# Moving ScalarE's square of the convolution output within the projection of a streaming encoder

### What is the reference?

```python
def conformer_conv_branch(h, w_in, dw, dw_b, ln_g, ln_b, w_out):
    p = jnp.einsum('bsd,de->bse', h, w_in)
    a, b, z = jnp.split(p, 3, axis=-1)
    u = a * jax.nn.sigmoid(b)
    u = lax.conv_general_dilated(u, dw[:, None, :], window_strides=(1,),
        padding=[(CONV_WIDTH - 1, 0)], feature_group_count=CONV_INNER, ...) + dw_b
    u = layernorm(u, ln_g, ln_b)
    u = jax.nn.silu(u) * jax.nn.silu(z)
    return jnp.einsum('bse,ed->bsd', u, w_out)
```

### What was edited?

For blocks 0 to 4, ScalarE squares v and issues its store behind the next block's first tanh, not in front of it. For block 5 it does so behind the second tanh of block 7, ahead of the third. Blocks 6 and 7 stay where they are.

```diff
                             if c == 0:
                                 history_in(g, e)
                             tanh_b(g, e, c)
+                            if c == 0 and e >= 3:
+                                square_v(g, e - 3)
+                                v_out(g, e - 3)
+                            if c == 1 and e == 7:
+                                square_v(g, 5)
+                                v_out(g, 5)
                         shuffle_u(q, g, e, range(4, 8))
-                        square_v(g, e - 2)
-                        v_out(g, e - 2)
                     history_out(g, 7)
```

### Where does the old version spend its time?

One profiled execution on the slowest core, in us unless ns is written; L12 is line 12 of the kernel. 1 busy time (PEld: TensorE's weight loads), 2 busy tenths in 40 slices (PEclk: granted clock), 3 DMA queues, 4 the chain that ended last, 5 costly groups with the idle time before them and its releaser, 6 DMA issues.

```text
span 1995.8 us, 35127 instructions; the slowest of 8 cores (1982.5 to 1995.8 us)
## 1 busy us (share of the span) xinstructions
PE 1912.6 (96%) x12025; PEld 1069.5 (54%) x12176; DVE 898.1 (45%) x1415; ACT 812.9 (41%) x1377; POOL 656.1 (33%) x492
## 2 busy tenths in 40 slices
PE   5999999989999999999999999999999999999997
PEld 1565445556445556544556644545654455664453
DVE  2334813533742643481352283364248135228335
ACT  4115533312645522553342363552255334236333
POOL 4562140156110069214017411106921401741100
PEclk9999999999999999999999999999999999999999
DMA  9667422557842348752245573324875224553312
GB/s 214 126 142 146 105 49 48 86 118 161 217 95 41 51 93 211 194 147 48 43 72 110 111 226 64 50 41 102 213 198 143 48 43 71 115 123 83 64 28 116
DMA packets 183129, 217.42 MB, mean 109 GB/s; under 512 B 114256, under 2 KB 125648, under 8 KB 179632
## 3 DMA queue, kind: packets, MB, share of 16 engines
q0 software_dynamic: 51888, 116.32, 31.0%
q1 hardware_dynamic: 53504, 72.69, 12.9%
q10 hardware_dynamic: 77568, 26.16, 5.7%
HBM read 238.67 MB, written 38.34 MB: 139 GB/s over the span
## 4 chain that ended last, share of the span: by engine, by line
PE 86%; DMA 4%; DVE 3%; ACTq 3%; issue 2%; ACT 2%; SPq 0%; DVEq 0%
PE ps L475 21%; PE ps L533 21%; PE ps L414 19%; PE ps L489 11%; PE ps L433 6%; PE ps L402 3%; ACTq L359 3%; DMA vd<-creg 2%; PE ps L512 2%; PE ps L450 1%; PE ps L452 1%; DMA wr<-w 1%; DMA creg<-creg 1%; ACT tmp L635 1%; DVE x L823 1%
## 5 line engine op out<-in xcount | busy, mean ns | idle before, releaser
L1028 POOL TENSOR_TENSOR cw<-band,prm_sb 128x2560 bf16<-128x2560 f32 x96 | 451.1, 4721 | 209.3 <-PE ps L433 97.0
L1019 POOL DMA_DIRECT2D wr<-w x308 | 165.7, 544 | 1027.2 <-PE ps L475 413.2
L414 PE MATMUL ps<-slot,wr 128*128 128x512 bf16 (+3 forms) x2258 | 471.3, 364 | 20.8 <-DVE rb L841 8.5
L475 PE MATMUL ps<-slot,wr 128*128 128x512 bf16 (+4 forms) x2258 | 467.6, 356 | 2.6
L414 PEld LDWEIGHTS ps<-slot,wr 128*128 128x128 bf16 x2304 | 225.7, 99 | 245.2 <-issue 41.2
L475 PEld LDWEIGHTS ps<-slot,wr 128*128 128x128 bf16 x2304 | 214.2, 97 | 191.6 <-issue 0.2
L905 DVE SCALAR_TENSOR_TENSOR slot<-ps,bs,slot 128x512 bf16<-128x512 f32 (+2 forms) x144 | 99.9, 695 | 353.6 <-ACT slot L666 320.9
L533 PE MATMUL ps<-vreg,wr 128*128 128x512 bf16 (+3 forms) x1152 | 229.8, 359 | 8.2 <-DVE x L924 6.6
L666 ACT ACTIVATE slot<-ps 128x512 bf16<-128x512 f32 (+4 forms) x288 | 156.7, 549 | 193.9 <-PE ps L475 192.2
L841 DVE SCALAR_TENSOR_TENSOR creg<-tmp,ps 128x512 bf16<-128x512 f32 (+3 forms) x126 | 80.1, 636 | 340.9 <-ACT tmp L635 325.3
L489 PE MATMUL ps<-wr,slot 128*128 128x512 bf16 x1032 | 227.6, 379 | 1.3
(11 more groups left out here) (64 smaller groups left out, 1385.5 us busy)
## 6 DMA issues: line engine op xcount, KB each, us to landing
wr<-w POOLq DMA_DIRECT2D x308, 256.0 KB, 5.5
vd<-creg ACTq DMA_DIRECT2D x48, 352.0 KB, 5.1
vreg<-vd SPq DMA_DIRECT2D x48, 352.0 KB, 4.1
wr<-wps POOLq DMA_DIRECT2D x48, 256.0 KB, 10.9
x<-x POOLq DMA_DIRECT2D x8, 1024.0 KB, 10.9
band<-band SPq DMA_DIRECT2D x48, 160.0 KB, 4.8
creg<-creg SPq DMA_DIRECT2D x168, 45.0 KB, 2.5
creg<-creg ACTq DMA_DIRECT2D x168, 45.0 KB, 2.5
```

The source lines that it names most:

```text
L414: mm = q.matmul(out=o[:, 0:wab(g, c)], lhsT=wr[:, w, k * 128:k * 128 + 128], rhs=hn(g, c)[:, k, lo(g, c):], start=(k == 0), stop=(k == NQ ...
L475: mm = q.matmul(out=o[:, 0:wzo(g, c)], lhsT=wr[:, w, k * 128:k * 128 + 128], rhs=hn(g, c)[:, k, zo(g, c):], start=(k == 0), stop=(k == NQ ...
L1019: q.dma_start(out=wr[:, n % NS, :], in_=piece).then_inc(d_w[n % NS], 16)
L1028: q.tensor_tensor(out=cw[2 * (e % 2) + h].rearrange("r g (c i) -> r g c i", i=P), in0=half_band.rearrange("r (g i) -> r g i", i=P).unsquee ...
```

### What were the times without the change?

| what | value |
|---|---|
| median of 3 runs | 1994.58 us |
| lowest run | 1992.64 us |
| the profiled execution | 1997.39 us |
| its span on the slowest core | 1995.8 us |
| TensorE matmul busy | 1912.6 us (96%) |
| VectorE busy | 898.1 us (45%) |
| ScalarE busy | 812.9 us (41%) |
| square of v (line 673) | 48 times, 1353 ns each |

### Did it help?

New time over old: 0.9917, so faster.

| what | before | after |
|---|---|---|
| median, both kernels run side by side | 1997.96 us | 1985.32 us |
| ratio of the times | | 0.9917, 95% interval 0.9892 to 0.9942 |
| span of the slowest core, profiled execution | 1995.8 us | 1978.4 us |

The change makes the kernel 0.83% faster, about 16.6 us (0.0083 x 1997.96) with an interval of 11.6 to 21.6 us. The median falls only by 12.6 us, because it also counts executions in which a die ran at a lower clock; the ratio leaves those out.

What follows compares the result with a forecast made beforehand. The prediction took TensorE, busy 96% of the span, to bound the kernel. Its terms 7.9 + 1.8 + 2.8 made 12.5 us at most, counted as 11, for a forecast of 1984 us, range 1977 to 1995.

Steps and rivals of the forecast that it cites:

- 7.9 us for the square: Statistics matmuls (line 450): six TensorE waits for the square of block five, 7.9 us in all, should all go.
- 1.8 us for the store: Convolution of block seven (line 433): 1.8 us of eviction waits go where it waited for block five's store, issued 5 us earlier.
- Blocks zero to four, 2.8 us: Fold: the square holds the next tanh perhaps 0.7 us too long; four places of 0.7 us, about 2.8 us gained.
- The rival, 2025 us: Statistics: later squares of blocks zero to four come 1 us late in each of 30 places; about 2025 us, no chance given.
- 1.5 us for waits that might come anew: Of 12.5 us at most, 11 were counted, as the store and the fold may find other waits.

### Why was the prediction right, and which terms were off?

The measured cause: ScalarE takes its instructions in order, and behind a block's last tanh it stood at four DMA issues of about 2.8 us. What came next, the square and the store of an earlier block (and behind them the next block's first tanh), was late for TensorE. The change takes the square and the store out from that place. It pays in two places of nearly equal size. Block five moved alone gave 0.9957 of the time before, blocks zero to four alone gave 0.996, and the product is the measured 0.9917.

*Direction and time.* Forecast were 1984 us and a gain of 11 us; the median is 1985.32 us, and by the ratio the gain is 16.6 us (11.6 to 21.6). The direction and the place of both gains were right. The forecast gain lies just below the measured interval, so the nearness of the two times is in part luck.

*Block five, 7.9 us for the square and 1.8 us for the store.* The forecast was that two waits of TensorE go: that of the statistics (the sums of v and its square over the channels) for the square of block five, and that of block seven's convolution for an eviction that waits for the store of block five. The sum of 9.7 us was well sized: block five alone measured 8.6 us (0.0043 x 1997), with 5.4 to 11.6 us by its interval. The 7.9 us for the square disappeared from the trace as forecast. But the two terms were added as if each could be had by itself, and they cannot. They are two waits in a row. With blocks zero to four moved and of block five only the square early, the ratio was 0.9968, and TensorE waited up to 10.8 us for evictions that waited for the store; with only the store early it was 0.9967, and TensorE waited 8.6 us for the square. With block five left where it was, blocks zero to four gave 0.996. So the 1.8 us did not measure what the store was worth: TensorE waited for the square first, which gave the store time to land and hid most of its price.

*Blocks zero to four, 2.8 us.* The forecast was that an earlier tanh saves TensorE 0.7 us in each of four places, all in the fold (a product of weights in two of the six layers). The place was right and the size was wrong: this is the term that was off. The ratio of 0.996 makes 8.0 us, with 5.4 to 10.4 us. Where blocks zero to four moved only in the four layers without a fold, the ratio was 1.0 (0.9986 to 1.0014). Two things were missed. First, I counted 0.7 us per place, the delay of a tanh in a layer without a fold. In the fold layers the issues ended only when that tanh already had its input, so the whole square (1.29 us) stood in its way. From the slowest core before to the slowest after, the fold's waits fell from 11.4 to 6.8 us, 4.6 us; on average over the eight cores they fell from 9.9 to 6.2 us. Second, behind such a wait TensorE sometimes ran at half clock, and the sum had no term for that: 15 matmuls took 5.09 us where the granted clock fell to 0.50 (1.2 GHz in place of 2.4), and 3.40 us at 1.00. On the slowest core before this shows in three of the four places (5.09, 5.09 and 4.57 us), about 4.6 us in all. Waits and clock together make some 9 us, which is within the measured interval. Over the two fold stretches 13 of 24 cores were below 1.00 in the three kernels that left those squares in front (the one before, block five alone, and the move in the other layers alone), and none of 40 in the five that moved them.

*The rival, 2025 us.* The forecast named one way to lose: the statistics might wait for the later squares of blocks zero to four. They did not: in the changed kernel the slowest core shows no wait of the statistics for the square at all, and the sum over any core is at most 0.5 us.

*Other waits.* The forecast kept back 1.5 us for waits that might come anew. One came: the convolution waits for its shuffle, 0 to 3.1 us per core. The longest, 2.41 us, cost more than itself: the convolution behind it took 4.85 us in place of 3.21 us.

### What carries over to other kernels?

On an engine that also issues DMAs, ask of each operation behind the issues who waits for it: in this kernel 2.8 us of issues and 1.4 us of work came between an input that was ready and a TensorE that was not fed. Waits that follow one another don't add up like separate sums: the second is listed only with what the first left over of it. Take away the first and look for what it hid, as here the 1.8 us for the store, which became up to 10.8 us once the square was early. And where a short wait of TensorE goes, look at the granted clock of the stretch behind it: behind one fold wait here the matmuls gave back 1.7 us more.

### What was not expected of the hardware?

The length of the wait alone did not settle the clock. In the kernel before, core 2 waited 2.00 us for a fold, and the 16 matmuls behind it took 5.30 us, at a granted clock of 0.72 on average (414 to 420 us):

```profile
413.78 0.60 PE L463 MATMUL ps<-wr 128*128 128x256 bf16 x4 [2.00 <-DVE creg L841]
414.21 5.30 PE L414 MATMUL ps<-slot,wr 128*128 128x512 bf16 x16
```

With blocks zero to four moved only in the layers without a fold, core 6 waited 3.51 us in a fold, and the same 16 matmuls took 3.62 us at a granted clock of 1.00 (436 to 442 us):

```profile
436.31 0.60 PE L463 MATMUL ps<-wr 128*128 128x256 bf16 x4 [3.51 <-DVE creg L845]
436.74 3.62 PE L414 MATMUL ps<-slot,wr 128*128 128x512 bf16 x16
```

What else decides it was not tried.

The new wait for the shuffle has one large case of 2.41 us. The chain of the kernel after shows the transfer that TensorE waited for (start us, us, what), and the timeline the convolution behind it:

```profile
1105.25 6.15 DMA creg<-creg
```

```profile
1111.83 4.85 PE L433 MATMUL ps<-creg,cw 128*128 128x176 bf16 x40 [2.41 <-DMA creg<-creg]
```

The same 40 matmuls take 3.21 us elsewhere; from 1114 to 1116 us the granted clock was 0.50 (1.2 GHz). So this wait cost some 4 us.

The last piece of that shuffle took 6.15 us to land, where the median is 2.5 us. The store of block five, 352 KB, had been issued on the same queue 5.3 us before it (at 1099.97). The Trainium skill says in "DMA: Bandwidth & Descriptors", section "Queues, rings and completion order", that each DMA engine takes the descriptors of a queue in their order. No run here shows that the store held up the shuffle: its median from issue to landing is 4.7 us, so it may have been over by then, and with the store put back behind the shuffle single cores still waited up to 1.6 us for a shuffle. The DMA engines were also full just then (a share of 1.04 and 298 GB/s from 1110 to 1112 us), so the cause stays open.
